# Two streamed columns per product, in groups of their own, where the modulation vectors change layout

## What was changed

The moving operand of `mod_turn` was a window of 128 columns of a constant, zero but for two columns, so that each product added its two columns to one group of 128 columns held open over all pieces. Now the moving operand is the two columns alone, and each product writes its own two columns of the bank, opening and closing its own group. The constant shrinks from 254 columns to 2, and with it the constant table.

```diff
-for _name, _w in ((...), ("swap", P), ("pick", 2 * P - 2),
+for _name, _w in ((...), ("swap", P), ("pick", 2),
...
                         for j in range(UC // P):
-                            first = n in (0, N_MOD1) and j == 0
-                            end = n in (N_MOD1 - 1, N_MOD - 1) and j == UC // P - 1
-                            last = mm(bank[7][:, 0:P], mod_part[n % 2][:, j * P:(j + 1) * P],
-                                      ck("pick", P, P - 2 - 2 * (n * UC // P + j)), start=first, stop=end)
+                            at_ = 2 * (n * UC // P + j)
+                            last = mm(bank[7][:, at_:at_ + 2], mod_part[n % 2][:, j * P:(j + 1) * P],
+                                      ck("pick", 2), start=True, stop=True)
...
-    put("pick", np.where((np.arange(2 * P - 2)[None, :] >= P - 2) & (np.arange(2 * P - 2)[None, :] < P)
-                         & (s % 32 == np.arange(2 * P - 2)[None, :] - (P - 2)), 1.0, 0.0))
+    put("pick", s % 32 == np.arange(2)[None, :])
```

More of the change, by code:

```diff
@@ L61 @@
 CK, _n = {}, 0
-for _name, _w in (("ident", P), ("ones", P), ("heads", P), ("before", P), ("swap", P), ("pick", 2 * P - 2),
+for _name, _w in (("ident", P), ("ones", P), ("heads", P), ("before", P), ("swap", P), ("pick", 2),
                   ("cos", TS), ("sin", TS), ("att", 2 * P), ("tri", 4 * P), ("level", 2 * LEVELS * P),
```

## The program it belongs to

```
def trunk_layer(x, cond, lw, ...):
    mod = (jax.nn.silu(cond) @ lw['w_mod'] + lw['b_mod']).reshape(bc, 6, 1, D_MODEL)
    h = rms_norm(x, lw['norm_mix']) * (1.0 + mod[:, 1]) + mod[:, 0]
    proj = h @ lw['w_in']
    ...
    x = x + mod[:, 2] * mix
    h2 = rms_norm(x, lw['norm_ffn']) * (1.0 + mod[:, 4]) + mod[:, 3]
    x = x + mod[:, 5] * hier_moe(h2, ...)
```

## The kernel as it stood

| | |
|---|---|
| time, median of 3 (lowest to highest) | 2188.59 us (2188.51 to 2188.84) |
| span of the profiled execution | 2184.8 us |
| TensorE matmul busy | 1905.4 us (87%), 12586 records |
| TensorE weight load busy | 1103.6 us (51%) |
| VectorE, ScalarE, GpSimd busy | 617.1, 364.0, 125.5 us |
| stretch 23 to 47 us: TensorE busy, granted clock | 18.00 of 24.00 us, 0.96 |
| stretch 47 to 60 us | 12.27 of 13.00 us, 0.87 |
| stretch 60 to 170 us | 106.91 of 110.00 us, 1.00 |
| load of `x_sb`: size, issue to landing | 1536.0 KB, 6.2 us |
| load of `const`: size, issue to landing | 2213.5 KB, 10.9 us |

### Its profile

The page is one execution under the profiler, slowest core; times in us unless marked ns, Lnnn a source line. Parts: engine busy times, 40 slices in busy tenths (PEclk is TensorE's granted clock), DMA queues, the critical chain, the costliest instruction groups (busy, mean ns, idle before and its releaser), DMA issues. The chain is left out here.

```text
span 2184.8 us, 30834 instructions
## 1 busy us (share of the span) xinstructions
PE 1905.4 (87%) x12586; PEld 1103.6 (51%) x12586; DVE 617.1 (28%) x1531; ACT 364.0 (17%) x749; POOL 125.5 (6%) x200
## 2 busy tenths in 40 slices
PE   6998777987999999999689986778889999999994
PEld 3555555655454544544345555566545454454442
DVE  3034567452101111010122436754510101101012
ACT  1111333121110101010021123331311010101101
POOL 0002022200000000000000112112000000000000
PEclk8999889997999999999899998999889999999997
DMA  8551000034998898989576310001389889898982
GB/s 320 213 199 47 15 1 2 30 141 180 400 379 349 354 376 355 376 346 379 219 283 231 135 49 1 1 16 35 120 344 387 354 354 376 353 377 344 375 355 97
DMA packets 43729, 506.35 MB, mean 232 GB/s; under 512 B 5104, under 2 KB 7152, under 8 KB 8688
## 3 DMA queue, kind: packets, MB, share of 16 engines
q1 hardware_dynamic: 41472, 502.98, 57.1%
q10 hardware_dynamic: 2160, 2.03, 0.3%
HBM read 502.90 MB, written 2.10 MB: 231 GB/s over the span
## 5 line engine op out<-in xcount | busy, mean ns | idle before, releaser
L1583 PE MATMUL bank<-arena 128*64 128x512 f32 x2048 | 447.1, 594 | 0.0
L1583 PEld LDWEIGHTS bank<-arena 128*64 128x64 f32 x2048 | 141.3, 136 | 281.4 <-issue 277.5
L1598 PE MATMUL bank<-arena 128*64 128x512 f32 x1024 | 226.8, 594 | 22.5 <-ACT arena L1694 20.8
L478 PE MATMUL bank<-arena 128*128 128x385 f32 x704 | 242.6, 502 | 4.2 <-ACT arena L914 4.2
L1561 PE MATMUL bank<-arena 128*128 128x128 f32 x1536 | 190.6, 282 | 45.3 <-DVE arena L1678 23.8
L1561 PEld LDWEIGHTS bank<-arena 128*128 128x128 f32 x1536 | 179.1, 194 | 78.6 <-DVE arena L1678 50.2
L478 PEld LDWEIGHTS bank<-arena 128*128 128x128 f32 x704 | 135.4, 196 | 96.7 <-issue 12.1
L1590 PE MATMUL bank<-arena 128*128 128x384 f32 (+2 forms) x768 | 174.9, 384 | 1.8 <-DVE arena L1678 1.8
L875 POOL TENSOR_TENSOR arena<-arena,const 128x256 f32<-128x256 f32 x168 | 123.4, 759 | 699.0 <-DVE arena L1219 565.3
L1590 PEld LDWEIGHTS bank<-arena 128*128 128x128 f32 x768 | 123.3, 190 | 59.8 <-issue 27.8
L1598 PEld LDWEIGHTS bank<-arena 128*64 128x64 f32 x1024 | 71.8, 135 | 155.6 <-issue 128.8
(11 more groups left out here) (250 smaller groups left out, 1805.1 us busy)
## 6 DMA issues: line engine op xcount, KB each, us to landing
arena<-in_exp_w SPq DMA_DIRECT2D x198, 2048.0 KB, 12.3
arena<-in_w_mod SPq DMA_DIRECT2D x48, 1024.0 KB, 5.8
arena<-in_w_in SPq DMA_DIRECT2D x22, 1024.0 KB, 8.3
arena<-in_w_out SPq DMA_DIRECT2D x8, 768.0 KB, 4.2
const<-in_const SPq DMA_DIRECT2D x1, 2213.5 KB, 10.9
arena<-in_w_rest SPq DMA_DIRECT2D x2, 1024.0 KB, 4.8
x_sb<-in_xT SPq DMA_DIRECT2D x1, 1536.0 KB, 6.2
out_yT<-arena SPq DMA_DIRECT2D x1, 1536.0 KB, 5.1
```

Of the source, the lines that this page charges most:

```text
L478: last = mm(b[:, 0:W - 2], w[:, c, j * P:(j + 1) * P], hT[:, c, 1:W - 1], start=(c == 0), stop=(c == KC - 1))
L1583: last = mm(b[HALF[j], :], Xg[:, c, j, :], unit[2 * m + j][:, c * DE:(c + 1) * DE], start=(c == 0), stop=(c == KC - 1))
L1598: last = mm(b[HALF[j], :], hidT[:, f_, j, :], unit[4 + j][:, lo:lo + 512], start=(f_ == 0), stop=(f_ == FC - 1))
```

## Measured

The kernel needs nearly the same time, 0.24% more.

| | before | changed |
|---|---|---|
| time, median of 20 runs each | 2188.60 us | 2194.61 us |
| ratio to before, 95% interval | | 1.0024 (1.0016 to 1.0031) |
| span of the profiled execution | 2184.8 us | 2191.5 us |
| mean granted TensorE clock of that span | 0.948 | 0.942 |

One run of the kernel before took 4929.28 us; the ratio leaves it out, and it is not the quotient of the two medians (1.0027). Among the 20 runs of the changed kernel the time goes with the clock: 2186.60 us at 0.947, 2199.02 us at 0.937.

A forecast was written before the change was run, and what follows sets the result against it. TensorE was taken to bound the kernel between projections (busy 106.91 of 110 us), `w_mod` waits ahead of them. Gains of 1.4, 0.2 and 0.4 us sum to 2.0 us, giving 2186.6 us, between 2181.5 and 2190.5.

The forecast's parts named there:

- The step that failed: Sixteen turns ahead of the projections, eight per layer, where TensorE waits for `w_mod`: shortening them moves nothing.
- The other side: Clock falls earlier ahead of the projections; first 32 projection records go from 12.3 towards 21 us in one layer: about 2195 us; slower 0.12.
- The turns between the projections: 32 turns where TensorE is busy: 14 ahead of a piece gain 1.4 us, 18 ahead of a projection 0.2 us.
- the weight load sets the pace: In the turns' records, 128x128 weight loads stay the limit; only streaming behind the last load goes, some 0.1 us.
- The constant table: Ahead of the first block: loses 126 of 3749 KB that it waits for, about 11 us; gain 0.4 us.
- the sum: Whole kernel: the gains of 1.4, 0.2 and 0.4 us make 2.0 us.

## Afterwards

### Why the prediction was wrong

**The main cause.** The kernel took 2194.61 us in place of 2188.60 us because TensorE, when it streams two columns in place of 128 per product, is granted a lower clock, above all where it waits for `w_mod` ahead of the projections: 0.72 in place of 0.89 and 0.88 in the two layers, and 0.85 in place of 1.00 in the second layer's first projections. With the first projections these stretches grew by 1.0 and 4.5 us in the two traces. Two columns in these products alone, with 128 in all others and every tile in the same place, took the kernel from 2183.57 us to 2188.80 us. The Trainium skill, "TensorE: Matmul & The Clock Gate", Part 1, section "What's actually happening", has it that "the default state is throttled, and activity releases the throttle". The traces agree: in the kernel before, the first piece, behind 9.90 us of idle time, took 1.93 us for its sixteen records, at the lower of the two levels (1.2 GHz), and the third took 1.07 us, at the upper (2.4 GHz). Whether it is the columns left out or the 0.1 us by which each turn is shorter that the clock follows, no run parts.

**The step that failed** is that shortening the turns ahead of the projections "moves nothing", since TensorE waits there for `w_mod` anyway. That holds for work that gets shorter at the same clock. Here the work taken away was also what the engine did between its waits. In the kernel before, waits of 1.86 and 0.94 us passed without a fall; in the changed one a wait of 1.96 us was followed by a piece at half speed. The clock also came up later: the second layer's third piece took 1.88 us in place of 1.07 us. In four traces with two columns there and four with 128, the means differ by 5.6 us, of which 3.8 us lie ahead of the projections, in the very stretch where nothing was to move. Nor is a stretch that waits for a DMA safe when TensorE slows: in the second layer it was busy 24.23 of 30.60 us there in place of 21.48 of 27.94 us, and the loads came in at 318 in place of 355 GB/s. A piece's buffer is reloaded only after its products (in the first 50 us of the kernel before, the queue of the loads waited 26.3 us for them), so slower products plausibly delay the next loads; no run takes this link alone.

**The other side was named, with too small a chance.** The prediction told of the clock falling ahead of the projections, gave it 2195 us and a chance of 0.12 for slower. That this number lies so near the measured one is luck: it stood for about 9 us in the first projections of one layer, and these lost 1.8 us in the second layer and nothing in the first, where they already ran at 0.86 before (12.21 us, and 12.10 us after). The rest of the loss came elsewhere. The range ended at 2190.5 us, below the measured time.

**The turns between the projections: the size was right, the sign mostly not.** The prediction had it that what a turn gives up there is gained: 1.4 us, 14 turns ahead of a piece at 0.1 us, and 0.2 us for the others. A turn ahead of a piece did fall from 0.64 to 0.53 us, and a whole layer's rest of turns from 106.08 to 105.35 us where the clock held, 0.73 us or twice that in two layers. But with two columns there the clock held in only two of the eight layers traced, and with 128 in all eight. In the other six it fell behind one turn that waits 1.3 us for VectorE's copy: the 32 projection records that follow took 12.13 to 12.29 us in place of 10.52 us, and the rest of the turns about 0.95 us more than before. In the mean of these traces this is a loss of 1.1 us per kernel in place of a gain. In whole times it does not show clearly: with two columns in these products alone the kernel took 2184.46 us, with 128 in all 2183.57 us.

**That the weight load sets the pace** held: two-column records followed each other no faster than before, at about 0.11 us each at full clock, and the four loads of a turn took 0.52 us in both kernels. The Trainium skill, "TensorE: Matmul & The Clock Gate", section "LDWEIGHTS (loading the stationary operand)", gives a load as its columns divided by 1.2 in ns, an estimate of 107 ns for 128 columns. The traces agree with their 0.11 us at full clock; at the lower clock eight two-column records took 1.87 us, about 0.21 us each.

**The constant table.** 0.4 us were forecast from its smaller load. The load landed after 10.7 in place of 10.9 us and VectorE began the first layer 0.15 us earlier, but the first product of a piece came 0.21 us later, since it then waited for `w_mod` itself: no gain. And the sum had not reckoned with addresses at all, though their effect can be as large as the whole result: with 128 columns streamed and a constant of 128 columns the kernel took 0.9977 of before, with the constant padded to 254 columns 1.0001. The changed kernel, with two columns of constant, has no such gain; its GpSimd products take 760 ns.

**The groups of their own** cost nothing: with 128 columns in each and every tile where it was, the ratio is 1.0001 (0.9992 to 1.0010).

### What to carry to other kernels

Work that seems free to remove because TensorE waits there may be what holds its clock up. Where the granted clock of a waiting stretch is near full, price the change by what the work behind it takes at the other level, and forecast that as a likely case. An experiment that resizes a constant should pad the table to its old size, or the moved tiles can hide or feign the effect that is looked for. Where the weight load sets the pace of small products, cutting the streamed columns saves only what runs behind the last load.

### What the runs showed of the hardware that was not expected

- The speed of an engine can hang on where its tiles lie: 168 GpSimd products of 128x256 float32 took 759 ns each in the kernel before, 666 ns when the tiles behind the constant lay 504 bytes lower, and 760 ns when they lay 1008 bytes lower. GpSimd's busy time in them fell from 123.4 to 107.9 us, and the kernel's time by about 5 us (ratio 0.9977 against 1.0001); that these products alone made that gain was not tried.
- Changes in a waiting stretch reach behind it: in the second layer the first 32 projection records took 10.52 us at a clock of 1.00 and 12.35 us at 0.85, with not one instruction of theirs changed.
- The clock behind the same short wait went with the columns streamed around it: behind the turn that waits for VectorE's copy (1.23 us with 128 columns, 1.34 us with two), 32 projection records took 10.52 us in all eight layers traced with 128 columns between the projections, and 12.13 to 12.29 us in six of eight with two.
